# The output-projection tiles of a hybrid decoder block, each set one attention head earlier

## The chip, the cores and the metric

The kernel runs on the 8 cores of one Trainium2 chip. Each core takes one prompt of 2048 tokens and 64 sample tokens (16 sequences of 4) through both layers; the cores do not talk to each other. The metric is the device time of the slowest core in microseconds.

On each core five engines work side by side and meet only at semaphores: the tensor engine (PE, matmuls into eight PSUM banks of 128 x 512 f32), the vector engine (DVE), the scalar engine (ACT, activations), GpSimd (POOL, some elementwise work and most weight loads) and SP (the other transfers). Each engine takes its instructions in the order in which the program lists them.

## The reference

```python
def _layer(x, attn_fn, h0_re, h0_im, p):
    z = _rmsnorm(x, p['norm1_g']) @ p['w_in']
    q, k, v, u, g = jnp.split(z, [o1, o2, o3, o4], axis=-1)
    q = _rmsnorm(q.reshape(b, t, N_HEADS, HEAD_DIM), p['q_norm_g'])
    k = _rmsnorm(k.reshape(b, t, N_KV_HEADS, HEAD_DIM), p['k_norm_g'])
    attn, k_state, v_state = attn_fn(q, k, v, p['attn_sinks'])      # sliding window of 128, ALiBi, sinks
    ssm, h_re, h_im = _s5_branch(u, h0_re, h0_im, p)
    gates = jax.nn.sigmoid((g + p['b_gate']).astype(jnp.float32)).astype(x.dtype)
    g_attn, g_ssm = jnp.split(gates, 2, axis=-1)
    mixed = g_attn * (attn @ p['w_attn_o']) + g_ssm * (ssm @ p['w_ssm_o'])
    x = x + mixed @ p['w_out']                                       # the tiles that are moved
    hdn = jax.nn.relu(_rmsnorm(x, p['norm2_g']) @ p['w_up'])
    x = x + (hdn * hdn) @ p['w_down']
    return x, k_state, v_state, h_re, h_im
```

D_MODEL is 1024, there are 8 heads of 64 and 2 layers.

## The kernel before

The tokens of a core lie along the free dimension: X holds 8 x 128 rows of the model dimension by 2112 columns. They are worked on in four blocks: blocks 0 to 2 have 512 columns, block 3 has 576 (512 of the prompt and the 64 of the samples), in pieces of 256 and 320. A layer runs blocks 0 to 3 through the mixing part and then all columns through the feed-forward part.

The mixing part of a block, in the tensor engine's order (function block in pe_program):

1. key and query units: five projections (ten in block 3), each squared by ACT, summed by a small matmul (stat), brought to a root by ACT (L1172, L1174) and normed by DVE (L1428). The units take the banks 0, 1, 4, 5 in turn, so in blocks 1 and 2 bank 0 is last used by the fifth unit, in block 3 by unit 8 of 0 to 9.
2. scores of head 0, the projection of the values, the last stat, scores of head 1.
3. eight heads: values(h), scores(h + 2), and in blocks 1 to 3 one output-projection tile of the block before.
4. in block 3 the sample attention, then eight gate tiles with square sums of a later block, and the rest of the block (projections of both branches, the state-space part, the second gates).

An output-projection tile is a group of 8 matmuls (L660) that reads the mixed activations GA and writes bank i % 2. DVE adds it to the residual stream X; this is what frees the bank. The weights come in chunks of 512 KB into a ring of six slots, one chunk for two tiles.

Around a head h the engines do this, each in its own order:

- PE: values(h) waits for mask h on DVE; scores(h + 2) wait for the exponential of head h + 1, which frees their banks.
- ACT: exponential of head h + 2 (L1195), and between two of them the log and the exponential that make one head's denominator (L1229, L1231). After head 4's it also copies a state tile.
- DVE (all L1425): attention h (the product with the denominator), mask of head h + 2, residual of tile h, and then a part of the next block's norm (L1428, blocks 0 to 2) and of the state-space scan.

The lines of DVE's order, which the change leaves as they are, with filler(h) beginning with the residual of tile h:

```python
for h in range(8):
    attn(h)
    if h < 6:
        mask(h + 2)
    filler(h)
```

The wait for a bank is made by claim: it waits for the semaphore and the count under which the bank's last user was entered in occ. All waits of one engine stand in its instruction stream, so an instruction that waits holds up everything behind it on its engine.

Of the kernel before, what the change touches and what calls it, by code (L numbers as in the profile page):

```python
# [80 lines left out]
def subs_of(b):  # L81
    return [(0, 512)] if b < 3 else [(0, 256), (256, 320)]
# [187 lines left out]
def build_program():  # L270
# [41 lines left out]
    with stack:  # L312
# [3 lines left out]
        def sem(name):  # L316
            return stack.enter_context(nc.semaphore(name))
# [58 lines left out]
        GA, PT, Ma, Mb = (A2[k] for k in ("GA", "PT", "Ma", "Mb"))  # L376
# [131 lines left out]
        mix_done = sem("mix_done")  # L508
        mixd_done = sem("mixd_done")
        res_done = sem("res_done")  # L510
# [131 lines left out]
        def pe_program(pe):  # L642
            n, w = Count(), Waiter(pe)
            occ = {}

            def claim(bank):

                if bank in occ:
                    w.wait_ge(*occ[bank])

            def take():

                li = n.up("load") - 1
                w.wait_ge(w_in[li % RING], 16 * (li // RING + 1))
                return WR[li % RING]

            def group(out, pairs):
                m = len(pairs) - 1
                for i, (lh, rh) in enumerate(pairs):
                    mm = pe.matmul(out, lhsT=lh, rhs=rh, start=(i == 0), stop=(i == m))  # L660
                mm.then_inc(mm_done, 1)
                n.up("mm")

            def square_sums(piece, subs, banks):

                w.wait_ge(sq_done, n.up("sq"))
                for bank, (o, wd) in zip(banks, subs):
                    if piece == 0:
                        claim(bank)
                    mm = pe.matmul(PSUM[:, bank, 0:wd], lhsT=oned[:, :], rhs=SQ[piece % 2][:, o:o + wd], start=(piece == 0), stop=(piece == 7))  # L670
                mm.then_inc(mm_done, 1)
                n.up("mm")
                if piece == 7:
                    for bank in banks[:len(subs)]:
                        occ[bank] = (rs_ln, n.up("rs_ln"))

            def turn_bx(l, c, gi):

                w.wait_ge(tab_step, tab_mark["BX", l])
                w.wait_ge(ident_in, 16)  # L680
                bank = 7 - (4 * c + gi) % 2
                claim(bank)
                for i in range(4):
                    tr = pe.transpose(out=PSUM[:, bank, i * 128:(i + 1) * 128], in_=BXS[l][c][:, 4 * gi + i, :], identity=ident[:, :])
                tr.then_inc(bx_turned, 1)
                occ[bank] = (bm_out, n.up("bm"))

            def lag_table(l, part):

                w.wait_ge(tab_step, tab_mark["BX", l])  # L690
                w.wait_ge(tab_step, tab_mark["nC", l])
                if part == 0:
                    claim(7)
                for s in range(8 * part, 8 * part + 8):
                    for c in range(2):
                        mm = pe.matmul(PSUM[:, 7, 32 * s:32 * s + 32], lhsT=BXS[l][c][:, s, :], rhs=CD[:, c, 32 * s:32 * s + 32],  # L696
                                       start=(c == 0), stop=(c == 1))
                if part == 1:
                    mm.then_inc(k_lag, 1)
                    occ[7] = (tm_out, 10 * (l + 1))  # L700

            def ssm_x(b, gi):

                if gi == 0:
                    w.wait_ge(up_in, n.up("up", 128))
                    w.wait_ge(up_in2, n.at("up"))
                claim(6)
                claim(7)
                for i in range(4):
                    s = 4 * gi + i  # L710
                    pe.matmul(PSUM[:, 6, i * 128:(i + 1) * 128], lhsT=BM[:, 0, s, :], rhs=UP[:, s, 0:128], start=True, stop=True)
                    mm = pe.matmul(PSUM[:, 7, i * 128:(i + 1) * 128], lhsT=BM[:, 1, s, :], rhs=UP[:, s, 0:128], start=True, stop=True)
                mm.then_inc(x_done, 1)
                occ[6] = occ[7] = (xev_done, n.up("xev"))
# [35 lines left out]
            def scores(b, h, qk_base):  # L750
                i, rows = h // 2, slice(64 * (h % 2), 64 * (h % 2) + 64)
                ns = len(subs_of(b))
                w.wait_ge(qk_done, qk_base + ns * (i + 2))
                w.wait_ge(carried, 2 * n.at("blk") + 2)
                claim(2)
                claim(3)
                Sv = PSUM[:, 2:4, :].rearrange("p a (t c) -> p (a t) c", t=2)
                keys, qs = KT[rows, 128:640], R2[rows, i, 0:512]
                for t in range(3):
                    pe.matmul(Sv[:, t, :], lhsT=keys[:, 128 * t:128 * t + 128], rhs=qs[:, 128 * t:128 * t + 256], start=True, stop=True)  # L760
                pe.matmul(Sv[:, 3, 0:128], lhsT=keys[:, 384:512], rhs=qs[:, 384:512], start=True, stop=True)
                pe.matmul(Sv[:, 3, 128:256], lhsT=KT[rows, 0:128], rhs=qs[:, 0:128], start=True, stop=True).then_inc(s_done, 1)  # L762
                occ[2] = occ[3] = (exp_done, n.up("exp"))

            def values(h):
                hp_ = h % 2
                bank = 4 + hp_
                w.wait_ge(eb_done, n.up("eb"))
                w.wait_ge(v_out, n.at("v"))
                w.wait_ge(pool_up, 2 * (n.at("blk") // 4 + 1))  # L770
                claim(bank)
                out, Pt = PSUM[:, bank, :], PT[:, hp_, 0:1024].rearrange("p (t c) -> p t c", t=4)
                for t in (0, 2, 1):
                    pe.matmul(out[:, 128 * t:128 * t + 256], lhsT=VTO[:, 1 + t, hp_, :], rhs=Pt[:, t, :], start=(t == 0), stop=False)  # L774
                pe.matmul(out[:, 384:512], lhsT=VTO[:, 4, hp_, :], rhs=Pt[:, 3, 0:128], start=False, stop=False)
                pe.matmul(out[:, 0:128], lhsT=VTO[:, 0, hp_, :], rhs=Pt[:, 3, 128:256], start=False, stop=True).then_inc(pv_done, 1)
                occ[bank] = (at_done, n.up("at"))
# [31 lines left out]
            def weights(k):  # L809

                return take()[:, :].rearrange("p (k n) -> p k n", k=k)

            def cols(W, i, k, per):

                return W[:, k, (i % per) * 128:(i % per + 1) * 128]

            def dense(key, pairs, wd, name, sm):
                bank = BANK[key]
                claim(bank)
                group(PSUM[:, bank, 0:wd], pairs)  # L820
                occ[bank] = (sm, n.up(name))
# [10 lines left out]
            def block(l, b):  # L832
# [47 lines left out]

                Wo = None
                scores(b, 1, qk_base)
                for h in range(8):
                    values(h)
                    if h + 2 < 8:
                        scores(b, h + 2, qk_base)
                    if b > 0:
                        if h == 0:
                            w.wait_ge(mix_done, n.up("mix", 8))
                        if h % 2 == 0:  # L890
                            Wo = weights(8)
                        dense((b - 1, "out", h, 0), [(cols(Wo, h, k, 2), GA[:, k, 0:512]) for k in range(8)], 512, "res", res_done)
                    if h == 2 and not first:
                        ssm_x(b, 2)
                    if first and h < 4:
                        for piece in (2 * h, 2 * h + 1):
                            square_sums(piece, subs_of(1), [0])
                    if first and h < 2:
                        lag_table(l, h)
                    if first and h in (2, 3):  # L900
                        for gi in range(4):
                            turn_bx(l, h - 2, gi)
                    if first and h in (4, 5):
                        ssm_x(b, h - 4)
# [22 lines left out]
                for i in range(8):  # L927
                    if i % 4 == 0:
                        Wo = weights(4)
# [56 lines left out]
                if b == 3:  # L986
                    w.wait_ge(mix_done, n.up("mix", 8))
                    w.wait_ge(mixd_done, 8 * (l + 1))
                    for i in range(8):
                        if i % 2 == 0:  # L990
                            Wo = weights(8)
# [1301 lines left out]
```

## Time and profile before

| | us |
|---|---|
| median of 3 runs | 2000.06 |
| lowest and highest run | 1998.72, 2000.57 |
| the profiled execution, its own time | 2000.52 |
| its span on the slowest core, core 0 | 1999.4 |
| spans of the eight cores | 1990.1 to 1999.4 |
| mean granted TensorE clock, core by core | 0.960 to 0.963 |

The span goes from the first to the last instruction of a core; the device time is 1.1 us longer. In the page, PE is the engine's matmuls, PEld its weight loads, which run beside them, and L660 is the line of the helper that issues every dense group. In a timeline row the number in brackets is the time that the engine stood idle before the row, and behind the arrow stands what ended it.

### The profile page before, as it was taken

How to read it: one execution, taken by the hardware profiler on the slowest of the kernel's cores; microseconds unless marked ns; L12 is line 12 of the kernel's file. 1: busy time of each engine (PE TensorE's matmuls, PEld its weight loads, DVE VectorE, ACT ScalarE, POOL GpSimd, SP SyncE). 2: the span in 40 equal slices, each digit the busy share in tenths (PEclk: the TensorE clock that was granted, in tenths of full speed). 3: DMA queues.
4: the chain of work that ended last, by engine and by line, in shares of the span. 5: the costliest groups of instructions: out<-in, count | busy, mean ns of one | idle time of the engine just before them, and what ended most of it. 6: DMA issues, size and time to landing. Idle time of an engine off the chain costs nothing.

```text
span 1999.4 us, 33565 instructions; the slowest of 8 cores (1990.1 to 1999.4 us)
## 1 busy us (share of the span) xinstructions
PE 1788.9 (89%) x10716; PEld 1012.5 (51%) x10878; DVE 1180.2 (59%) x2256; ACT 743.5 (37%) x1258; POOL 618.8 (31%) x841
## 2 busy tenths in 40 slices
PE   4667898979899999999997889898888999999998
PEld 1532444546655555565554444444565555555554
DVE  6464867756685566734355768595567644443434
ACT  6552646455422211122226455554543111112111
POOL 3002323150333444333331241515123333333332
PEclk9578999998999999999997899999899999999999
DMA  9616844334372354644103343434437121222214
GB/s 237 163 28 136 233 127 120 117 101 122 89 148 43 54 84 65 95 74 75 43 22 85 92 130 106 136 107 120 104 113 125 22 35 30 43 43 43 43 22 174
DMA packets 83463, 187.38 MB, mean 94 GB/s; under 512 B 32608, under 2 KB 35808, under 8 KB 83232
## 3 DMA queue, kind: packets, MB, share of 16 engines
q0 software_dynamic: 43568, 143.85, 32.9%
q1 hardware_dynamic: 39728, 41.40, 7.1%
q8 instruction: 94, 1.54, 0.3%
q14 instruction: 73, 0.60, 0.1%
HBM read 214.17 MB, written 36.73 MB: 125 GB/s over the span
## 4 chain that ended last, share of the span: by engine, by line
PE 73%; DVE 10%; issue 6%; ACT 5%; DMA 2%; POOL 2%; SPq 1%; DVEq 0%; ACTq 0%; POOLq 0%
PE PS L660 64%; PE PS L670 1%; PE PS L696 1%; DVE a_Ma L1425 1%; PE PS L760 1%; ACT a_Xc L1060 1%; ACT a_PT L1195 1%; DVE a_GA L1425 1%; SPq L601 1%; DMA a_UY<-a_UP 1%; PE PS L774 1%; DVE X L1425 1%; POOL a_GA L2088 1%; DVE H L1425 1%; DVE a_Mb L1425 1%
## 5 line engine op out<-in xcount | busy, mean ns | idle before, releaser
L1425 DVE TENSOR_TENSOR X<-X,PS 128x512 f32<-128x512 f32 (+2 forms) x720 | 425.4, 593 | 467.6 <-PE PS L660 456.6
L660 PE MATMUL PS<-XN,wr 128*128 128x512 bf16 (+3 forms) x3485 | 637.9, 337 | 44.1 <-DVE XN L1428 14.4
L660 PEld LDWEIGHTS PS<-XN,wr 128*128 128x128 bf16 x3536 | 347.1, 99 | 289.8 <-issue 55.9
L660 PE MATMUL PS<-b_H,wr 128*128 128x512 bf16 (+1 forms) x2514 | 467.8, 342 | 10.2 <-DVE X L1425 7.7
L2108 POOL TENSOR_TENSOR b_H<-b_R 128x512 bf16<-128x512 bf16 (+1 forms) x320 | 295.1, 923 | 559.7 <-ACT b_R L1362 558.9
L1362 ACT ACTIVATE b_R<-PS 128x512 bf16<-128x512 f32 (+1 forms) x320 | 167.1, 522 | 736.2 <-PE PS L660 727.1
L660 PEld LDWEIGHTS PS<-b_H,wr 128*128 128x128 bf16 x2560 | 247.4, 98 | 220.0 <-issue 10.8
L2023 POOL DMA_DIRECT2D wr<-wab x154 | 82.4, 537 | 493.5 <-PE PS L660 289.3
L660 PE MATMUL PS<-b_XN,wr 128*128 128x512 bf16 x1006 | 223.5, 379 | 0.9
L660 PEld LDWEIGHTS PS<-b_XN,wr 128*128 128x128 bf16 x1024 | 100.1, 98 | 117.2
L660 PE MATMUL PS<-a_GA,wr 128*128 128x512 bf16 (+2 forms) x626 | 124.5, 349 | 4.9 <-DVE a_GA L1425 3.1
L660 PE MATMUL PS<-a_UY,wr 128*128 128x512 bf16 (+2 forms) x346 | 76.8, 368 | 21.0 <-DVE a_UY L1425 10.7
L2088 POOL TENSOR_TENSOR a_GA<-a_GA,a_RSq 128x512 bf16<-128x512 bf16 (+1 forms) x64 | 74.0, 1170 | 60.9 <-DVE a_RSq L1425 60.6
L1066 ACT ACTIVATE SQ<-X 128x512 bf16<-128x512 f32 (+1 forms) x128 | 79.6, 636 | 30.9 <-DVE X L1425 21.2
L660 PE MATMUL PS<-a_R,wr 128*128 128x512 bf16 (+2 forms) x443 | 77.4, 328 | 13.4 <-DVE a_GA L1425 9.3
L660 PEld LDWEIGHTS PS<-a_GA,wr 128*128 128x128 bf16 x640 | 60.0, 99 | 50.6 <-issue 9.0
L1637 DVE TENSOR_TENSOR_SCAN a_Xc<-MAGT,a_Ma 128x512 bf16<-128x512 f32 x64 | 83.5, 1308 | 3.4 <-DVE a_Ma L1425 0.3
L1428 DVE SCALAR_TENSOR_TENSOR XN<-X,par,RS 128x512 bf16<-128x512 f32 (+1 forms) x96 | 79.0, 850 | 0.3 <-DVE TS L1425 0.2
L670 PE MATMUL PS<-SQ,oned 128*128 128x512 bf16 (+2 forms) x144 | 46.4, 371 | 35.7 <-ACT SQ L1066 28.4
L1278 ACT ACTIVATE a_GA<-PS,par 128x512 bf16<-128x512 f32 (+1 forms) x80 | 48.8, 612 | 58.7 <-PE PS L660 58.0
L1195 ACT ACTIVATE a_PT<-PS 128x1024 bf16<-128x1024 f32 x64 | 65.3, 1020 | 2.3 <-PE PS L762 0.8
L760 PE MATMUL PS<-a_R,a_KT 64*128 64x256 bf16 x192 | 35.0, 293 | 33.8 <-ACT a_PT L1195 22.5
(214 smaller groups left out, 1820.2 us busy)
## 6 DMA issues: line engine op xcount, KB each, us to landing
wr<-wab POOLq DMA_DIRECT2D x154, 512.0 KB, 4.4
wr<-wf POOLq DMA_DIRECT2D x64, 512.0 KB, 6.9
wr<-wa POOLq DMA_DIRECT2D x22, 512.0 KB, 11.1
wab<-wr SPq DMA_DIRECT2D x22, 512.0 KB, 11.6
wab<-wa POOLq DMA_DIRECT2D x22, 512.0 KB, 6.5
yt<-X SPq DMA_DIRECT2D x3, 2048.0 KB, 8.7
X<-xt SPq DMA_DIRECT2D x2, 2048.0 KB, 32.2
X<-xt SPq DMA_DIRECT2D x1, 2304.0 KB, 20.6
```

Source lines behind the costliest of these rows:

```text
L660: mm = pe.matmul(out, lhsT=lh, rhs=rh, start=(i == 0), stop=(i == m))
L670: mm = pe.matmul(PSUM[:, bank, 0:wd], lhsT=oned[:, :], rhs=SQ[piece % 2][:, o:o + wd], start=(piece == 0), stop=(piece == 7))
L760: pe.matmul(Sv[:, t, :], lhsT=keys[:, 128 * t:128 * t + 128], rhs=qs[:, 128 * t:128 * t + 256], start=True, stop=True)
L1066: act.activation(out=SQ[piece % 2][:, 0:wd], in_=X[:, piece, c0:c0 + wd], func=AF.Square).then_inc(sq_done, 1)
L1195: act.activation(out=PT[:, h % 2, 0:1024], in_=PSUM[:, 2:4, :].rearrange("p a c -> p (a c)"), func=AF.Exp).then_inc(exp_done, 1)
L1362: act.activation(out=B["R%d" % (j % 2)][:, 0:wd], in_=PSUM[:, i % 3, 0:wd], func=AF.Relu).then_inc(relu_done, 1)
L1425: return dve.tensor_tensor(out=out, in0=a, in1=b, op=o)
L1428: return dve.scalar_tensor_tensor(out=out, in0=a, scalar=s, in1=b, op0=o0, op1=o1)
L1637: dve.tensor_tensor_scan(out=Xg[:, c, :], data0=mt, data1=Ma[:, c, :], initial=0.0, op0=ALU.mult, op1=ALU.add).then_inc(g_done, 1)
L2023: pool.dma_start(out=WR[li % RING][:, :], in_=src).then_inc(w_in[li % RING], 16)
L2088: pool.tensor_tensor(out=GA[:, i, o:o + wd], in0=GA[:, i, o:o + wd], in1=T[:, 0:wd], op=ALU.add).then_inc(mix_done, 1)
L2108: pool.tensor_tensor(out=B["H%d" % (x % 2)][:, j, 0:wd], in0=R[:, 0:wd], in1=R[:, 0:wd], op=ALU.mult).then_inc(hf_done, 1)
```

## The change

On the tensor engine every output-projection tile among the heads stands one head earlier. Tile 0 stands in front of the values of head 0, behind the scores of head 1; tile h + 1 stands where tile h stood, behind scores(h + 2); behind the values of head 7 there is no tile any more. The wait for the mixed activations and the waits for the weight chunks go with the tiles. Nothing is added or removed, and the other engines' programs are the same.

```diff
                 Wo = None
                 scores(b, 1, qk_base)
+
+                def out_tile(i, Wo):
+                    if i % 2 == 0:
+                        Wo = weights(8)
+                    dense((b - 1, "out", i, 0), [(cols(Wo, i, k, 2), GA[:, k, 0:512]) for k in range(8)], 512, "res", res_done)
+                    return Wo
+
+                if b > 0:
+                    w.wait_ge(mix_done, n.up("mix", 8))
+                    Wo = out_tile(0, Wo)
                 for h in range(8):
                     values(h)
                     if h + 2 < 8:
                         scores(b, h + 2, qk_base)
-                    if b > 0:
-                        if h == 0:
-                            w.wait_ge(mix_done, n.up("mix", 8))
-                        if h % 2 == 0:
-                            Wo = weights(8)
-                        dense((b - 1, "out", h, 0), [(cols(Wo, h, k, 2), GA[:, k, 0:512]) for k in range(8)], 512, "res", res_done)
+                    if b > 0 and h < 7:
+                        Wo = out_tile(h + 1, Wo)
```

The tensor engine's order from the scores of head 1 on, in block 1 of layer 0, before. L760 to L762 are scores, L774 to L776 values, L660 with a_GA an output-projection tile; in brackets stand the semaphores waited for: qk_done is the norm of a key or query unit, eb_done the mask, exp_done the exponential, res_done a residual.

```order
311 L760 MATMUL PS<-a_R,a_KT 128x256 [waits exp_done]
312 L760 MATMUL PS<-a_R,a_KT 128x256 x2
313 L761 MATMUL PS<-a_R,a_KT 128x128
314 L762 MATMUL PS<-a_R,a_KT 128x128
315 L774 MATMUL PS<-a_PT,a_VTO 128x256 [waits eb_done,v_out,rsq_ln]
316 L774 MATMUL PS<-a_PT,a_VTO 128x256 x2
317 L775 MATMUL PS<-a_PT,a_VTO 128x128
318 L776 MATMUL PS<-a_PT,a_VTO 128x128
319 L760 MATMUL PS<-a_R,a_KT 128x256 [waits exp_done]
```

The same place in the changed kernel:

```order
311 L760 MATMUL PS<-a_R,a_KT 128x256 [waits exp_done]
312 L760 MATMUL PS<-a_R,a_KT 128x256 x2
313 L761 MATMUL PS<-a_R,a_KT 128x128
314 L762 MATMUL PS<-a_R,a_KT 128x128
315 L660 MATMUL PS<-a_GA,wr 128x512 [waits mix_done,w_in5,qk_done]
316 L660 MATMUL PS<-a_GA,wr 128x512 x7
317 L774 MATMUL PS<-a_PT,a_VTO 128x256 [waits eb_done,v_out,rsq_ln]
318 L774 MATMUL PS<-a_PT,a_VTO 128x256 x2
```

Tile 0 with its wait for the last unit's norm stands ahead of values 0 and of the scores of head 2; it stood behind both.

The tensor engine around the values of head 2, same block, before: tile 1, values 2, scores of head 4, tile 2.

```order
333 L660 MATMUL PS<-a_GA,wr 128x512 x8
334 L774 MATMUL PS<-a_PT,a_VTO 128x256 [waits eb_done,at_done]
335 L774 MATMUL PS<-a_PT,a_VTO 128x256 x2
336 L775 MATMUL PS<-a_PT,a_VTO 128x128
337 L776 MATMUL PS<-a_PT,a_VTO 128x128
338 L760 MATMUL PS<-a_R,a_KT 128x256 [waits exp_done]
339 L760 MATMUL PS<-a_R,a_KT 128x256 x2
340 L761 MATMUL PS<-a_R,a_KT 128x128
341 L762 MATMUL PS<-a_R,a_KT 128x128
342 L660 MATMUL PS<-a_GA,wr 128x512 [waits w_in0,res_done]
```

In the changed kernel: tile 2, values 2, scores of head 4, tile 3.

```order
334 L660 MATMUL PS<-a_GA,wr 128x512 [waits w_in0,res_done]
335 L660 MATMUL PS<-a_GA,wr 128x512 x7
336 L774 MATMUL PS<-a_PT,a_VTO 128x256 [waits eb_done,at_done]
337 L774 MATMUL PS<-a_PT,a_VTO 128x256 x2
338 L775 MATMUL PS<-a_PT,a_VTO 128x128
339 L776 MATMUL PS<-a_PT,a_VTO 128x128
340 L760 MATMUL PS<-a_R,a_KT 128x256 [waits exp_done]
341 L760 MATMUL PS<-a_R,a_KT 128x256 x2
342 L761 MATMUL PS<-a_R,a_KT 128x128
343 L762 MATMUL PS<-a_R,a_KT 128x128
344 L660 MATMUL PS<-a_GA,wr 128x512 [waits res_done]
```

Tile 2, which waits for the residual of tile 0, has passed the values of head 2 and the scores of head 4.

## Rows read from the trace of the kernel before

**Rows 1.** The page, busy time by engine and the chain that ended last.

```profile
PE 1788.9 (89%) x10716; PEld 1012.5 (51%) x10878; DVE 1180.2 (59%) x2256; ACT 743.5 (37%) x1258; POOL 618.8 (31%) x841
...
PE 73%; DVE 10%; issue 6%; ACT 5%; DMA 2%; POOL 2%; SPq 1%; DVEq 0%; ACTq 0%; POOLq 0%
```

**Rows 2.** Values (L774), what ended PE's idle time: us, times.

```profile
  ACT a_RSq L1172: 2.7, 4
```

**Rows 3.** Timeline, layer 1, block 1: start us, us, engine, line, tiles, idle.

```profile
1186.60 0.50 PE L760 MATMUL PS<-a_R,a_KT 64*128 64x256 bf16 x3
...
1187.90 0.49 PE L774 MATMUL PS<-a_PT,a_VTO 128*128 128x256 bf16 x3 [0.69 <-ACT a_RSq L1172]
...
1188.58 0.75 DVE L1428 SCALAR_TENSOR_TENSOR a_R<-PS,par,a_RSq 128x512 bf16<-128x512 f32 x1 [1.17 <-ACT a_RSq L1174]
...
1189.53 0.48 PE L760 MATMUL PS<-a_R,a_KT 64*128 64x256 bf16 x3 [1.03 <-ACT a_PT L1195]
...
1191.79 0.49 PE L774 MATMUL PS<-a_PT,a_VTO 128*128 128x256 bf16 x3
```

**Rows 4.** Timeline, same stage: residual 0, values 2, residual 1.

```profile
1192.59 0.68 DVE L1425 TENSOR_TENSOR X<-X,PS 128x512 f32<-128x512 f32 x1
...
1194.61 0.49 PE L774 MATMUL PS<-a_PT,a_VTO 128*128 128x256 bf16 x3
...
1196.69 0.69 DVE L1425 TENSOR_TENSOR X<-X,PS 128x512 f32<-128x512 f32 x1
```

**Rows 5.** Timeline, same stage: values 3, scores of head 6, residual 3.

```profile
1197.87 0.49 PE L774 MATMUL PS<-a_PT,a_VTO 128*128 128x256 bf16 x3
...
1202.08 0.48 PE L760 MATMUL PS<-a_R,a_KT 64*128 64x256 bf16 x3 [0.79 <-ACT a_PT L1195]
...
1202.76 0.69 DVE L1425 TENSOR_TENSOR X<-X,PS 128x512 f32<-128x512 f32 x1
```

**Rows 6.** Timeline, same stage: from values 5 to values 7.

```profile
1204.34 0.49 PE L774 MATMUL PS<-a_PT,a_VTO 128*128 128x256 bf16 x3
...
1205.10 0.68 ACT L1229 ACTIVATE a_RSq<-PS,par 64x512 f32<-64x512 f32 x1 [0.69 <-PE PS L776]
...
1206.52 1.02 ACT L1195 ACTIVATE a_PT<-PS 128x1024 bf16<-128x1024 f32 x1
...
1207.60 1.89 PE L660 MATMUL PS<-a_GA,wr 128*128 128x512 bf16 x8
1207.65 0.69 DVE L1425 TENSOR_TENSOR a_PT<-a_PT,EB 128x1024 bf16<-128x1024 bf16 x1 [0.35 <-ACT a_PT L1195]
...
1208.37 0.69 DVE L1425 TENSOR_TENSOR X<-X,PS 128x512 f32<-128x512 f32 x1
...
1209.32 0.49 PE L774 MATMUL PS<-a_PT,a_VTO 128*128 128x256 bf16 x3
```

**Rows 7.** Timeline, same stage: attention 7.

```profile
1211.60 0.69 DVE L1425 TENSOR_TENSOR a_R<-PS,a_RSq 64x512 bf16<-64x512 f32 x1
```

**Rows 8.** Timeline, layer 0, block 3: unit 8, scores 2, residuals, sample part.

```profile
443.74 0.46 DVE L1428 SCALAR_TENSOR_TENSOR a_R<-PS,par,a_RSq 128x256 bf16<-128x256 f32 x1
...
448.20 0.48 PE L760 MATMUL PS<-a_R,a_KT 64*128 64x256 bf16 x3 [1.20 <-ACT a_PT L1195]
...
451.25 0.68 DVE L1425 TENSOR_TENSOR X<-X,PS 128x512 f32<-128x512 f32 x1
...
454.69 0.69 DVE L1425 TENSOR_TENSOR X<-X,PS 128x512 f32<-128x512 f32 x1
...
474.67 0.27 PE L799 MATMUL PS<-a_PT,a_VS 64*64 64x256 bf16 x1 [2.68 <-DVE a_PT L1425]
```

**Rows 9.** Windows: us, busy of PE, PEld, DVE, ACT, POOL, then clock.

```profile
226.00:229.00 3.00, 1.28 (x13) 0.90 (x11) 1.83 (x3) 2.88 (x6) 1.59 (x3) 1.00 1.02 240
229.00:232.60 3.60, 3.60 (x12) 1.30 (x11) 2.50 (x4) 1.93 (x3) 0.00 (x0) 0.53 1.04 223
1408.00:1411.00 3.00, 2.93 (x11) 1.30 (x11) 1.52 (x4) 1.03 (x2) 0.00 (x0) 0.64 1.05 210
```

## The prediction

> **What bounds the kernel now.** I read the page first: the tensor engine is busy 89% of the span and holds 73% of the chain that ended last [rows 1]. So time is won or lost where this engine stands still, and a wait added to it counts in full unless an earlier wait goes. Then I read the timeline of the stage in which the change lies, the eight heads of one block. It runs eight times, but only six times with projection tiles (blocks 1, 2 and 3 of both layers). I take layer 1, block 1, as the model of the four stages of blocks 1 and 2, and layer 0, block 3, for the two of block 3.
>
> In the model stage the tensor engine stands still three times: 0.69 us before the first values, 1.03 us before the scores of head 2 [rows 3], 0.79 us before the scores of head 6 [rows 5]. The first of them is there in all four stages of its kind: 2.7 us in 4 times [rows 2]. Between them it has no gap: values, scores and tile make 1194.61 - 1191.79 = 2.82 us a head [rows 3, 4], of which the tile is 1209.32 - 1207.60 = 1.72 [rows 6] and values with scores the other 1.10. In block 3 the gaps are 1.20 before the scores of head 2 [rows 8] and again the 0.79, which I take over from the model.
>
> **What the change moves.** Nothing is added or removed: 8 tiles of 8 matmuls in each of six stages stand one head earlier, tile 0 before values 0, tile h+1 where tile h stood. The weight waits go with them. Vector, scalar and GpSimd keep their order, and that is the point. On the vector engine the residual that empties tile h stands behind the masks of head h+2: attention h, mask h+2, residual h. Tile h+2 writes the same bank as tile h and so waits for residual h. Before, tile h+2 stood behind values h+2, and these need mask h+2 anyway, so the residual was just 0.7 us behind something already waited for and one tile's and one values' time had passed since. Now tile h+2 stands ahead of values h+2. Queued behind the waiting tile are values h+2 and scores h+4, for which the scalar engine waits.
>
> **The first tile, blocks 1 and 2.** Its bank 0 was last used by the fifth query/key unit, and is free when the norm of that unit has been written: 1188.58 + 0.75 = 1189.33 [rows 3]. I allow 0.1 us from a releaser's end to the start behind it, as from the exponential's end (1206.52 + 1.02 = 1207.54) to the mask at 1207.65 [rows 6]. The tensor engine arrives at 1187.90 - 0.69 = 1187.21. So tile 0 waits 1189.45 - 1187.21 = 2.24 us. The old waits of 0.69 and 1.03 pass under it and the tile. Net +0.52.
>
> **The first tile, block 3.** Bank 0 was last used by unit 8, normed at 443.74 [rows 8], two microseconds ahead. The tile starts at once and covers the 1.20. This is what the change can give: 1.20 us, twice.
>
> **The tiles behind a residual.** From values 5 to the end of residual 5 the chain is values, log, exponential of the denominator, exponential of head 7, mask 7, residual 5: 1208.37 + 0.69 - 1204.34 = 4.72 [rows 6], with the 0.1 4.82. The scalar engine takes the denominator of h before the exponential of h+2, so this holds for every h. The tensor engine alone would come from values h to the new place of tile h+2 in 2.82 + 1.10 = 3.92. Tile 2 therefore waits 0.90. Tile 7 has no scores in front of it: values 6 alone take 1207.60 - (1204.34 + 2.82) = 0.44, it arrives after 3.26 and waits 1.56. Tile 5 goes by values 3 and residual 3, with the state copy of the scalar engine between: 1202.76 + 0.69 - 1197.87 + 0.1 = 5.68 [rows 5], against 3.92 + 0.79 (the scores' wait, which stays) = 4.71, waits 0.97. Tile 3 goes by the vector engine, which between residual 0 and residual 1 has no idle time: 1196.69 + 0.69 - 1192.59 + 0.1 = 4.89 [rows 4]. Tile 2 starts 0.68 + 0.1 after residual 0 starts, and 2.82 later the engine is at tile 3: 3.60, waits 1.29. In block 3 there is no norm of the next block on the vector engine there: 454.69 + 0.69 - 451.25 + 0.1 = 4.23 [rows 8], waits 0.63. Tiles 1, 4 and 6 wait for nothing new: their chain is as long as tile 2's, and the wait of the tile before has given them that time.
>
> **The end of the stage, blocks 1 and 2.** Tile 7 no longer stands behind values 7 and no longer covers their denominator. The first square sum behind the first gate tile needs attention 7: 1211.60 + 0.69 - 1209.32 + 0.1 = 3.07 after values 7 start [rows 7], and the engine is there after 0.44 + 1.72 = 2.16, waits 0.91. In block 3 values 7 are followed by the sample part, whose wait of 2.68 [rows 8] hangs on its own scores; these move with values 7 and the wait stays as it is.
>
> **Weights, queues.** Each weight chunk is wanted one head earlier and its slot is free one tile earlier. No tile in these stages waited for a weight; the first head's tile ran as soon as the scores of head 2 were through [rows 3]. At nothing; if a chunk were late the bound is one head, 2.8 us, once. SP and GpSimd are passed by no moved instruction.
>
> **Sum.** Blocks 1 and 2: 2.24 + 0.90 + 1.29 + 0.97 + 0.79 + 1.56 + 0.91 = 8.66, less 0.69 + 1.03 + 0.79 = 2.51: +6.15, four times +24.6. Block 3: 0.90 + 0.63 + 0.97 + 0.79 + 1.56 = 4.85 less 1.20 + 0.79 = 1.99: +2.86, twice +5.7. Together +30.3. The clock: after the stretch from 226 with 1.28 us of matmuls in 3 us, the next 3.6 us had a granted clock of 0.53, near the lower level of 1.2 GHz, and tile 0 took twice its time [rows 9], that is 1.7 us more. The same stands at 1408 to 1411 at a clock of 0.64 [rows 9], the first tile of layer 1's block 3. There the gap ahead goes, so I take that one as gone: -1.7. In blocks 1 and 2 the gap before tile 0 is one of 2.24 in place of 0.69 and 1.03 with values between; I take as many low stretches as before. 30.3 - 1.7 = +28.6 on the profiled execution's 2000.52: 2029.1. The median of the runs shown lies 0.46 below that execution, so **2028.7**.
>
> **Rivals.**
> First, two banks are enough: the residual waits do not bind, as if residual h stood ahead of mask h+2. Left are tile 0, the scores and the square sum: 2.24 + 0.79 + 0.91 - 2.51 = +1.43, four times; 0.79 - 1.99 = -1.20, twice; +3.3 - 1.7 gives 2002, no change. For it: no tile waits for its bank now (the 2.82 a head has no gap). Against it: the order on the vector engine and the 4.82 against 3.92. The Trainium skill (Trace Analysis, Optimizing Tensor Performance) has this as its rule: independent groups should rotate through different banks so that one's evacuation runs under the next. These tiles do rotate over two. By the rule the time would be this rival's; by the rows the rotation is too short for an evacuation that is queued behind a mask.
> Second, faster: tile 0 fills every gap at the head of the stage. -(0.69 + 1.03) four times, -1.20 twice: -9.3, 1991. It needs bank 0 free at 1187.2, so before the norm; it decides otherwise from 0.5 us of lateness on, and the row shows 2.1.
> Third, half of it given back: vector and scalar work piled up behind the stage hides under waits that follow later. Only waits on things that the tensor engine does not feed could swallow a delay; if half did, +15, 2015. Against it: the releasers behind the stage are fed by it.
> Fourth, slower still: each tile 0 of blocks 1 and 2 runs at the lower clock, up to four times 1.7: 2033 to 2036. For it: the longer gap. The Trainium skill (Trace Analysis, Matmul Optimizations) says the engine scales with utilization, so matmuls should run back to back in batches; that speaks for this rival, with the price from rows 9.
>
> **Numbers.** Forecast 0.60, two banks enough 0.08, faster 0.05, half 0.12, slower still 0.12, the rest 0.03. The range is 2013 to 2036. This kernel's measurement tells about 0.2%, 4 us, from no change: faster 0.05, same 0.08, slower 0.87.
>
> **What would show it.** In the changed profile: tile 0 of blocks 1 and 2 starts 2.2 us late behind the norm line of the vector engine (L1428); tiles 2, 3, 5 and 7 start behind the residual (L1425 on X) with 0.9, 1.3, 1.0 and 1.6; values 0 no longer wait for the log, scores of head 2 for nothing; the first square sum waits for attention 7; values 0 to values 7 grows from 21.4 us (1187.90 to 1209.32) to about 25. In block 3 tile 0 follows the scores without a gap. The forecast is wrong if the tiles carry no wait on X, or if the stage grows as said and the span does not.

## The result, and the profile after

The changed kernel takes 2037.66 us (median of 5 runs), the kernel before 2000.06 (median of 5): a ratio of 1.0187, 95% interval 1.0172 to 1.0202. That is 37.6 us more, where 28.6 were forecast, and 1.7 us above the top of the range. Some executions, two of these five among them, ran in a slower state in which the cores of one die show a lower granted clock, and the ratios and intervals here and below leave them out. The profiled execution has a span of 2036.5 on its slowest core, core 1. Before, the slowest was core 0 with 1999.4, and core 1 took 1998.6 at a mean granted clock of 0.960. Core 1 is compared with core 1 below.

The page of the changed kernel: busy time by engine, the chain that ended last, and the group of the projection tiles (busy us, mean ns of one | idle before them, and what ended it).

```profile
PE 1813.0 (89%) x10878; PEld 1015.6 (50%) x10878; DVE 1178.1 (58%) x2256; ACT 743.6 (37%) x1258; POOL 619.1 (30%) x841
PE 71%; DVE 11%; issue 7%; ACT 6%; DMA 2%; SPq 1%; POOL 1%; DVEq 0%; ACTq 0%; POOLq 0%
L660 PE MATMUL PS<-a_GA,wr 128*128 128x512 bf16 (+2 forms) x640 | 131.4, 358 | 36.9 <-DVE X L1431 24.7
```

The group of the projection tiles before:

```profile
L660 PE MATMUL PS<-a_GA,wr 128*128 128x512 bf16 (+2 forms) x626 | 124.5, 349 | 4.9 <-DVE a_GA L1425 3.1
```

Against [rows 1] the share of busy time stays at 89% and the other engines do the same work. (Before, 162 of the 10,878 matmul records are missing, so the two busy times of the tensor engine cannot be subtracted.) New is what the last line of the changed page shows: the projection tiles now stand behind 36.9 us of idle time instead of 4.9. Of it 24.7 were ended by DVE's addition to X, the residual (L1425 before, L1431 now; the diff shifts lines by 6). The forecast for these four waits a stage was (0.90 + 1.29 + 0.97 + 1.56) x 4 + (0.90 + 0.63 + 0.97 + 1.56) x 2 = 27.0.

The six stages that hold the change, as windows of core 1. Each window runs from the scores of head 1 to the same place of the next block, that of block 3 into the feed-forward part. So it holds the heads and all that follows them in the block. Columns: window, length, busy us of PE, PEld, DVE, ACT, POOL, granted clock, DMA share, GB/s. Before:

```profile
224.00:330.10 106.10, 95.69 (x559) 48.10 (x559) 77.32 (x149) 57.97 (x88) 32.35 (x48) 0.98 0.50 141
330.10:444.40 114.30, 100.57 (x636) 56.21 (x636) 80.95 (x157) 62.11 (x111) 35.67 (x56) 0.97 0.38 113
444.40:587.60 143.20, 127.00 (x1026) 87.28 (x1026) 96.29 (x208) 67.00 (x118) 36.13 (x57) 0.94 0.53 121
1185.70:1290.40 104.70, 94.12 (x558) 47.53 (x557) 77.39 (x149) 57.97 (x87) 31.79 (x48) 1.00 0.41 121
1290.40:1403.40 113.00, 99.96 (x635) 56.17 (x634) 81.12 (x157) 61.87 (x111) 35.67 (x56) 0.97 0.40 114
1403.40:1546.80 143.40, 127.06 (x1026) 87.45 (x1026) 96.50 (x208) 67.15 (x119) 35.86 (x57) 0.94 0.54 118
```

After, the same stretches of the program:

```profile
221.20:335.10 113.90, 97.37 (x558) 48.70 (x557) 76.36 (x149) 57.92 (x87) 31.36 (x48) 0.97 0.46 133
335.10:459.40 124.30, 103.90 (x636) 57.05 (x635) 80.96 (x157) 62.05 (x111) 35.64 (x56) 0.95 0.36 104
459.40:603.70 144.30, 125.80 (x1026) 86.98 (x1026) 96.11 (x208) 67.03 (x118) 36.14 (x57) 0.95 0.51 126
1204.00:1318.70 114.70, 97.72 (x558) 48.48 (x557) 77.26 (x149) 57.95 (x87) 31.80 (x48) 0.97 0.37 111
1318.70:1441.20 122.50, 103.85 (x635) 57.44 (x634) 81.00 (x157) 61.93 (x111) 35.67 (x56) 0.94 0.37 105
1441.20:1585.60 144.40, 125.55 (x1027) 87.09 (x1026) 96.30 (x208) 67.05 (x118) 36.05 (x57) 0.95 0.48 118
```

Two things are to be seen. The four stages of blocks 1 and 2 grow by 7.8 to 10.0 us each, together from 438.1 to 475.4, that is +37.3; the two of block 3 grow by 1.1 and 1.0. And the granted clock falls in all of the first kind, while in block 3 it rises a little. At half clock the engine does half the work: the low stretch behind the gates, shown below, makes the same sixteen matmuls take 5.30 us instead of 3.61. So a stretch of length t with mean clock c holds 2 x (1 - c) x t at the lower level, and half of that is lost. With the unrounded clocks the four stages hold 17.1 us at the lower level before and 41.0 after. The difference of 23.9 costs 12.0 us, which leaves 25.3 that is not clock. The tensor engine's idle time in the four windows accounts for it: it grows by 24.8, from 47.8 to 72.6. In block 3 the low time goes from 34.2 to 27.4, a gain of 3.4, so 2.1 + 3.4 = 5.5 is not clock.

Where the 25.3 stand, in the timeline of the changed kernel, core 1, layer 1, block 1 (start us, busy us, engine, line, operands, idle before it and what ended it):

```profile
1206.01 0.75 DVE L1434 SCALAR_TENSOR_TENSOR a_R<-PS,par,a_RSq 128x512 bf16<-128x512 f32 x1 [1.17 <-ACT a_RSq L1180]
1206.90 1.89 PE L660 MATMUL PS<-a_GA,wr 128*128 128x512 bf16 x8 [2.26 <-DVE a_R L1434]
1208.62 0.49 PE L774 MATMUL PS<-a_PT,a_VTO 128*128 128x256 bf16 x3
...
1213.37 1.89 PE L660 MATMUL PS<-a_GA,wr 128*128 128x512 bf16 x8 [0.79 <-DVE X L1431]
...
1217.48 1.89 PE L660 MATMUL PS<-a_GA,wr 128*128 128x512 bf16 x8 [1.24 <-DVE X L1431]
...
1223.86 0.48 PE L760 MATMUL PS<-a_R,a_KT 64*128 64x256 bf16 x3 [0.79 <-ACT a_PT L1201]
1225.37 3.04 PE L660 MATMUL PS<-a_GA,wr 128*128 128x512 bf16 x8 [0.92 <-DVE X L1431]
1228.20 0.85 PE L774 MATMUL PS<-a_PT,a_VTO 128*128 128x256 bf16 x3
...
1233.53 1.89 PE L660 MATMUL PS<-a_GA,wr 128*128 128x512 bf16 x8 [1.38 <-DVE X L1431]
1235.25 0.49 PE L774 MATMUL PS<-a_PT,a_VTO 128*128 128x256 bf16 x3
...
1238.36 0.41 PE L670 MATMUL PS<-SQ,oned 128*128 128x256 bf16 x2 [0.78 <-DVE a_R L1431]
```

In order: tile 0 behind the norm, where [rows 3] had values 0; tile 2; tile 3; scores of head 6, as in [rows 5]; tile 5; tile 7; the first square sum. The two waits of 0.69 and 1.03 of [rows 3] are gone. From values 0 to values 7 the stage takes 1235.25 - 1208.62 = 26.6 us instead of 21.4. Tile 5 shows something else: 3.04 us for its eight matmuls instead of 1.89, and the values behind it 0.85 instead of 0.49. Windows of the changed kernel, core 1: ahead of and on that place, at tile 0 of layer 1's block 2, and at the first projection behind the gates:

```profile
1222.60:1226.00 3.40, 1.69 (x14) 0.99 (x12) 2.15 (x4) 3.26 (x5) 0.00 (x0) 0.99 0.13 54
1226.00:1229.40 3.40, 3.40 (x13) 1.51 (x12) 2.34 (x4) 0.19 (x1) 0.00 (x0) 0.50 0.00 0
1322.00:1325.40 3.40, 3.40 (x13) 1.41 (x11) 1.18 (x2) 0.00 (x0) 0.00 (x0) 0.57 0.86 349
1266.80:1270.20 3.40, 3.40 (x10) 1.14 (x9) 0.83 (x2) 0.60 (x1) 0.00 (x0) 0.52 0.24 98
```

In the first, 1.69 us of matmuls stand around the waits of 0.79 and 0.92; the next one runs at a clock of 0.50, which is the 1.2 GHz level. In the four stages of blocks 1 and 2 there are 5 low stretches before and 12 after, each some 3.4 us long. Both times one stands at tile 0 of each block 2 (in the third window above; 2.98 us for that tile in layer 0 before, 3.15 after), and two stand in the second half of the block 2 stages. New are four at tile 5, one in every stage, and three at the first projection behind the gates, some 41 us behind tile 5. There a wait of 2.06 us stands in both kernels. Layer 1, block 1, before:

```profile
1240.25 3.61 PE L660 MATMUL PS<-XN,wr 128*128 128x512 bf16 x16 [2.06 <-DVE a_GA L1425]
```

And after:

```profile
1265.99 5.30 PE L660 MATMUL PS<-XN,wr 128*128 128x512 bf16 x16 [2.06 <-DVE a_GA L1431]
```

The same sixteen matmuls behind the same wait take 3.61 us in the one and 5.30 in the other. So the gap alone does not decide. The other cores agree. In the 32 stages of blocks 1 and 2 of all eight cores, a low stretch stands at tile 5 in none before and in 27 after, at the first projection behind the gates in 3 and in 23, at tile 0 in 12 and in 14. Behind the new waits of tile 2 and tile 3 (0.79 and 1.24 or more) there is none in any of the 32.

Block 3 of layer 0, after:

```profile
469.87 1.89 PE L660 MATMUL PS<-a_GA,wr 128*128 128x512 bf16 x8 [0.58 <-DVE X L1431]
...
476.25 0.48 PE L760 MATMUL PS<-a_R,a_KT 64*128 64x256 bf16 x3 [0.79 <-ACT a_PT L1201]
477.76 2.95 PE L660 MATMUL PS<-a_GA,wr 128*128 128x512 bf16 x8 [0.92 <-DVE X L1431]
```

Tile 3 (the first line) waits 0.58 here; tile 2 waits 0.79 and tile 7 1.29, in layer 1 1.44. Here too tile 5 is slow (2.95), but behind the same waits it runs in 1.89 in layer 1. What block 3 loses there it more than wins back elsewhere: its low time fell.

### The profile page after: what moved, and what is told of

Same layout as the page of the kernel before. It is cut to its first block, busy times and chain, and to the rows that moved or that the text cites. A ratio compares the mean times of both kernels' runs of the same rounds, so it can differ in the third digit from the quotient of the medians.

```text
span 2036.5 us, 33727 instructions; the slowest of 8 cores (2026.2 to 2036.5 us)
## 1 busy us (share of the span) xinstructions
PE 1813.0 (89%) x10878; PEld 1015.6 (50%) x10878; DVE 1178.1 (58%) x2256; ACT 743.6 (37%) x1258; POOL 619.1 (30%) x841
## 4 chain that ended last, share of the span: by engine, by line
PE 71%; DVE 11%; issue 7%; ACT 6%; DMA 2%; SPq 1%; POOL 1%; DVEq 0%; ACTq 0%; POOLq 0%
PE PS L660 64%; DVE X L1431 2%; PE PS L670 1%; ACT a_PT L1201 1%; ACT a_RSq L1235 1%; DVE a_Ma L1431 1%; PE PS L696 1%; ACT a_Xc L1066 1%; DVE a_GA L1431 1%; DMA a_UY<-a_UP 1%; SPq L601 1%; POOL a_GA L2094 1%; DVE XN L1434 1%; DVE H L1431 1%; DVE a_Mb L1431 1%
## 5 line engine op out<-in xcount | busy, mean ns | idle before, releaser
L1431 DVE TENSOR_TENSOR X<-X,PS 128x512 f32<-128x512 f32 (+2 forms) x720 | 425.6, 594 | 464.5 <-PE PS L660 453.6
L660 PE MATMUL PS<-XN,wr 128*128 128x512 bf16 (+3 forms) x3536 | 648.9, 339 | 31.2 <-DVE XN L1434 12.6
L660 PEld LDWEIGHTS PS<-XN,wr 128*128 128x128 bf16 x3536 | 348.8, 100 | 287.6 <-issue 53.0
L660 PE MATMUL PS<-b_H,wr 128*128 128x512 bf16 (+1 forms) x2560 | 472.6, 343 | 7.8 <-DVE X L1431 7.7
L660 PEld LDWEIGHTS PS<-b_H,wr 128*128 128x128 bf16 x2560 | 247.6, 98 | 219.9 <-issue 10.8
L660 PE MATMUL PS<-b_XN,wr 128*128 128x512 bf16 x1024 | 226.7, 379 | 0.0
L660 PE MATMUL PS<-a_GA,wr 128*128 128x512 bf16 (+2 forms) x640 | 131.4, 358 | 36.9 <-DVE X L1431 24.7
L660 PEld LDWEIGHTS PS<-b_XN,wr 128*128 128x128 bf16 x1024 | 100.2, 98 | 117.2
L660 PEld LDWEIGHTS PS<-a_GA,wr 128*128 128x128 bf16 x640 | 60.4, 100 | 88.4 <-issue 49.4
L660 PE MATMUL PS<-a_UY,wr 128*128 128x512 bf16 (+2 forms) x352 | 77.9, 371 | 20.5 <-DVE a_UY L1431 10.7
L670 PE MATMUL PS<-SQ,oned 128*128 128x512 bf16 (+2 forms) x160 | 52.4, 375 | 42.8 <-ACT SQ L1072 34.2
L660 PE MATMUL PS<-a_R,wr 128*128 128x256 bf16 (+1 forms) x448 | 78.1, 329 | 12.8 <-DVE a_GA L1431 9.1
L1235 ACT ACTIVATE a_RSq<-PS,par 64x512 f32<-64x512 f32 x64 | 43.6, 682 | 88.0 <-PE PS L776 87.6
L1431 DVE TENSOR_TENSOR a_R<-PS,a_RSq 64x512 bf16<-64x512 f32 x64 | 44.0, 687 | 54.1 <-ACT a_RSq L1237 53.1
## 6 DMA issues: line engine op xcount, KB each, us to landing
X<-xt SPq DMA_DIRECT2D x2, 2048.0 KB, 33.6
```

The costliest lines, as they stand in the source:

```text
L1235: act.activation(out=LD, in_=PSUM[there, 4 + half, :], func=AF.Ln, bias=par[there, c:c + 1]).then_inc(den_ln, 1)
L1431: return dve.tensor_tensor(out=out, in0=a, in1=b, op=o)
```

## The experiments

The theory: on the vector engine residual h stands behind attention h and mask h+2, so with tiles one head earlier the tensor engine waits for it, and the low clock that follows some of these waits is the rest. Rivals are that the tiles themselves or tile 0's place cost the time, and that the clock would have fallen anyway. Each kernel ran beside the kernel before on the same chip (its median was 1999.99 for the first four experiments and 2000.77 for the last three). Where only two runs can be compared, both are given.

### The residual ahead of the mask

```diff
                 def filler(h):
-                    if b > 0:
-                        residual(b - 1, h)
...
                 for h in range(8):
+                    if b > 0:
+                        residual(b - 1, h)
                     attn(h)
                     if h < 6:
                         mask(h + 2)
```

> The changed kernel, with the vector engine's residual of tile h ahead of attention h and the mask of head h + 2. Chain theory (the residual queued behind the mask holds the tiles): the waits of tiles 2, 3, 5 and 7 on X vanish, 0.79 + 1.24 + 0.92 + 1.45 = 4.4 us a stage in blocks 1 and 2, 3.7 in block 3, and with them the low clock stretches in mid-stage; what stays is tile 0's 2.26, the scores' 0.79 and the square sum's 0.8 against 2.51 before: +1.3 four times, -1.2 twice, time 2001 to 2006. Rival (PSUM bank reuse or the order of tensor instructions as such costs the time, whatever stands on the vector engine): stays at 2030 or more.

2005.25 us, ratio to before 1.0023 (1.0012 to 1.0034). One edit on the vector engine, none on the tensor engine, and 32 of the 37.6 us are gone. The timeline of this kernel, core 2, layer 1, block 1 (tile 4, scores of head 6, first square sum):

```profile
1202.93 1.89 PE L660 MATMUL PS<-a_GA,wr 128*128 128x512 bf16 x8 [0.22 <-DVE X L1431]
...
1205.77 0.48 PE L760 MATMUL PS<-a_R,a_KT 64*128 64x256 bf16 x3 [0.52 <-ACT a_PT L1201]
...
1216.25 0.41 PE L670 MATMUL PS<-SQ,oned 128*128 128x256 bf16 x2 [0.80 <-DVE a_R L1431]
```

Tile 4 still waits for a residual, for 0.22 us, and the scores of head 6 wait about as much less than their 0.79. The square sum keeps its 0.80, as the forecast said it would in that case. As means of the eight cores the stages of blocks 1 and 2 stand 2.6 to 3.2 us above before (of which low clock is 1.4 each: 25.2 us of low time against 14.1) and those of block 3 stand 1.4 and 2.7 below. Of the fall against the changed kernel, the idle time of the six stages makes 25.6 us (means of the cores) and the clock 6.3 (12.7 us less at the lower level, half of it). The low stretches at tile 5 are gone in all 32 stages; those behind the gates are not, they stand in 27. The queue on the vector engine is shown as the cause of the tile waits; two banks are all but enough once the residual is not behind a mask.

### Tile 0 alone in front

The other tiles go back to where they stood.

```diff
-                    if b > 0 and h < 7:
-                        Wo = out_tile(h + 1, Wo)
+                    if b > 0 and h > 0:
+                        Wo = out_tile(h, Wo)
```

> The changed kernel, but only tile 0 stands early, tiles 1 to 7 as before the change. Chain theory: no tile waits for a residual; tile 0 waits 2.26 in blocks 1 and 2 in place of 0.69 and 1.03, values 2 may wait 0.2 for their mask: +0.5 to +0.8 four times, -1.0 twice, time 2000 to 2003. Rival (the first tile in front of the first values, which delays the whole head pipeline, is what costs): 2020 or more.

2018.37 and 2018.34 us: a miss by some 15 us, and close to the 2020 of the rival named beside it. The timeline, core 6, layer 1, block 1, shows what was overlooked (tile 0, values 0, values 1, scores of head 3):

```profile
1200.14 1.89 PE L660 MATMUL PS<-a_GA,wr 128*128 128x512 bf16 x8 [2.26 <-DVE a_R L1434]
1201.86 0.49 PE L774 MATMUL PS<-a_PT,a_VTO 128*128 128x256 bf16 x3
...
1202.94 0.50 PE L774 MATMUL PS<-a_PT,a_VTO 128*128 128x256 bf16 x3
...
1205.21 0.48 PE L760 MATMUL PS<-a_R,a_KT 64*128 64x256 bf16 x3 [1.66 <-ACT a_PT L1201]
```

With no tile between the scores of head 2 and values 1, the scores of head 3 meet the exponential of head 2 and wait 1.66. Per stage that is 2.26 + 1.66 + 0.79 - 2.51 = 2.2 and in four stages 8.8; the means of the cores give 9.0 after the clock is taken off. Another 8.3 is clock: 16.6 us more at the lower level. In 25 of the 32 stages a low stretch begins at tile 1, right behind the wait of 1.66; in the kernel before none begins there. So the tile cannot be moved out of its place without paying where it stood, and here too the clock takes as much as the waits.

### Block 3 alone

```diff
+                lead = b == 3
                 if b > 0:
                     w.wait_ge(mix_done, n.up("mix", 8))
-                    Wo = out_tile(0, Wo)
+                    if lead:
+                        Wo = out_tile(0, Wo)
...
-                    if b > 0 and h < 7:
-                        Wo = out_tile(h + 1, Wo)
+                    if b > 0 and not (lead and h == 7):
+                        Wo = out_tile(h + 1 if lead else h, Wo)
```

> The change in block 3 of both layers alone; blocks 1 and 2 as before. Chain theory: 0.79 + 0.58 + 0.92 + 1.44 + 0.79 - 1.99 = +2.5 twice, 2005, give or take a low clock stretch of 1.7 each. Rival (every stage costs a sixth of the 37.6): 2012.6.

2004.68 us, ratio 1.0022 (1.0012 to 1.0032), as the theory had it. The two stages stand 3.7 and 1.9 us above before (means of the cores). Block 3 has a small share in the 37.6; nearly all of it belongs to the four stages of blocks 1 and 2.

### Two of the waits filled with useless matmuls

All of the change stays. Three matmuls ahead of tile 5 and four ahead of tile 7 multiply ones by XN into bank 6, and nobody reads the result. They put work where the engine would wait, so only the clock can gain.

```diff
                     if b > 0 and h < 7:
+                        if h + 1 in {5: 3, 7: 4}:
+                            claim(6)
+                            for _ in range({5: 3, 7: 4}[h + 1]):
+                                pe.matmul(PSUM[:, 6, 0:512], lhsT=ones[:, :], rhs=XN[:, 0, 0:512], start=True, stop=True)
                         Wo = out_tile(h + 1, Wo)
```

> The changed kernel with useless matmuls added in two of the waits: three of 512 columns ahead of tile 5 (0.65 us in its 0.92 us wait) and four ahead of tile 7 (0.86 us in its 1.45), into a bank that is free there; their result is not used. Clock theory (about 10 of the 37.6 us come from low clock stretches that follow the two waits of 0.79 and 0.92 around the scores of head 6): the granted clock stays at 2.4 GHz there, 1.7 us less in each of the four stages, 2029 to 2033. Rival (the waits cost what they last and the clock nothing on the slowest core): 2037 to 2038; if the matmuls do not fit in the waits, more.

2032.73 us, ratio 1.0158 (1.0133 to 1.0184). Three of its four runs lie at 2030.5 to 2034.8, 3 to 7 us below the changed kernel, although work was added. The timeline of core 4, layer 1, block 1 (the useless matmuls, tile 5, tile 7), and under it a window over the heads:

```profile
1223.46 0.82 PE L901 MATMUL PS<-XN,ones 128*128 128x512 bf16 x3
...
1224.45 1.89 PE L660 MATMUL PS<-a_GA,wr 128*128 128x512 bf16 x7 [0.16 <-DVE X L1435]
...
1231.03 1.89 PE L660 MATMUL PS<-a_GA,wr 128*128 128x512 bf16 x8 [0.58 <-DVE X L1435]
```

```profile
1204.00:1237.00 33.00, 26.36 (x169) 14.59 (x173) 24.03 (x39) 21.38 (x29) 3.81 (x9) 1.00 0.35 112
```

Tile 5 runs in 1.89 us again, not 3.04, and the whole stretch is at a clock of 1.00. On all eight cores no stage has a low stretch at tile 5 any more, where 27 of 32 had one. In blocks 1 and 2 the time at the lower level is 20.9 us (mean of the cores) against 33.6 in the changed kernel and 14.1 before; half of the 12.7 between the first two is 6.4 us, and the mean span of the cores fell by 6.2. The waits in mid-stage bring the low clock, and the low clock costs on top of them.

### Tile 7 behind values 7 again

```diff
-                    if b > 0 and h < 7:
-                        Wo = out_tile(h + 1, Wo)
+                    if b > 0 and h != 6:
+                        Wo = out_tile(min(h + 1, 7), Wo)
```

> The changed kernel, but tile 7 stays behind the values of head 7. Chain theory: tile 7's wait for residual 5 (1.45) and the square sum's wait for attention 7 (0.78) go; values 7 come behind values 6 with no tile between and wait some 0.8 for mask 7: -1.4 us a stage in blocks 1 and 2, -0.6 in block 3, together -7: 2030 to 2032. Rival (the tail waits are paid by work that would be waited for anyway): 2037.

2028.47 and 2029.64 us, about 9 below the changed kernel and up to 1.5 below what was expected. On core 0, layer 1, block 1, values 7 and the first gate tile:

```profile
1228.71 0.49 PE L774 MATMUL PS<-a_PT,a_VTO 128*128 128x256 bf16 x3 [0.83 <-DVE a_PT L1431]
...
1231.17 1.89 PE L660 MATMUL PS<-XN,wr 128*128 128x512 bf16 x8
```

The waits of tile 7 and of the square sum are gone; values 7 wait 0.83 for their mask instead. In the mean of the cores the tensor engine's idle time falls by 6.0 us in the four stages and by 1.2 in the two, which is the 7 that was expected. The rest is clock: in blocks 1 and 2 the time at the lower level falls from 33.6 to 26.5 us. The low stretches at tile 5 stay, in 23 of 32 stages, while those behind the gates, where nothing was edited, fall from 23 to 6.

### Can the change be made to pay?

Block 3 alone, and there the residual ahead of the mask. Blocks 1 and 2 stay as in the kernel before. To the diff of the third experiment comes:

```diff
-                    if b > 0:
+                    if b > 0 and not (b == 3):
                         residual(b - 1, h)
...
                 for h in range(8):
+                    if b == 3:
+                        residual(b - 1, h)
                     attn(h)
```

> The change in block 3 alone, with the residual ahead of attention and mask there; blocks 1 and 2 as before the change. Chain theory: block 3 keeps the gain of its free first bank and has no residual wait: -1.2 to -1.4 us a stage, and one or two low clock stretches at tile 0 fewer, as in the run with residuals first (there block 3 took 1.4 and 2.7 us less than before): 1995.5 to 1998.5, faster than both. Rival (a tile ahead of the first values costs even with its bank free, the 1.4 and 2.7 come from where blocks 1 and 2 shifted the clock): 2000 or more.

1997.48 us, ratio 0.9986 (0.9959 to 1.0013), not to be told from before. The two stages do get shorter in the trace: 139.5 and 140.2 us against 141.2 and 142.2, means of the cores.

To this, in blocks 1 and 2, four useless matmuls ahead of the scores of head 2, where the engine waited 1.03 [rows 3]:

```diff
                     values(h)
+                    if h == 0 and b in (1, 2):
+                        claim(6)
+                        for _ in range(4):
+                            pe.matmul(PSUM[:, 6, 0:512], lhsT=ones[:, :], rhs=XN[:, 0, 0:512], start=True, stop=True)
                     if h + 2 < 8:
```

> As the run before, with four useless matmuls of 512 columns (0.86 us) in the 1.03 us wait ahead of the scores of head 2 in blocks 1 and 2, into a free bank. Clock theory: the low stretches at tile 0 of blocks 1 and 2 (12 among 32 stages in the eight cores' traces of before, 1.7 us each) go: 1 to 3 us less than without them, 1994 to 1996. Rival (low stretches at tile 0 come from something else or the slowest core does not gain): the same as without.

1995.41 us, ratio 0.9971 (0.9954 to 0.9989): 42 us below the changed kernel and some 5 below the kernel before (2 to 9 by the interval). On core 0, layer 1, block 1 (values 0, the useless matmuls, scores of head 2):

```profile
1189.53 0.49 PE L774 MATMUL PS<-a_PT,a_VTO 128*128 128x256 bf16 x3 [0.69 <-ACT a_RSq L1184]
1189.96 1.03 PE L900 MATMUL PS<-XN,ones 128*128 128x512 bf16 x4
...
1191.16 0.48 PE L760 MATMUL PS<-a_R,a_KT 64*128 64x256 bf16 x3 [0.17 <-ACT a_PT L1207]
```

The wait of 1.03 is filled but for 0.17. The low stretches at tile 0, in 13 of the 32 stages of the version without the useless matmuls, are all gone, but behind the gates there are 9 in place of 4. The time at the lower level in blocks 1 and 2 is 11.5 us against 14.0, worth 1.2 us. The four stages are no shorter for it (438.3 us against 438.2, means of the cores) and the runs don't separate the two versions, so what the filler adds stays open. The edits together beat the kernel before.

## Why the prediction missed

The direction and the mechanism of the waits held, the clock did not, and the median came out 9.0 us above the forecast. By steps:

- **Tile 0, blocks 1 and 2.** Forecast 2.24 behind the norm, measured 2.26. Right.
- **The tiles behind a residual.** Tile 2: 0.90 forecast, 0.79 measured. Tile 3: 1.29, 1.24 (up to 1.31 in the other stages). Tile 5: 0.97, 0.92. Tile 7: 1.56, 1.38 (1.23 to 1.45). In block 3 tile 3: 0.63, 0.58. Tiles 1, 4 and 6 wait for nothing, as said. In the model stage the terms are 0.05 to 0.2 us too large. That this is the queue on the vector engine, and not the tiles, is shown by moving the residual: 32 us gone.
- **Scores of head 6 and square sum.** 0.79 forecast, 0.79 measured; 0.91 forecast, 0.78 measured (1.04 in layer 0, block 2). Returning tile 7 to its place removed the last one together with tile 7's own wait.
- **The gains.** The waits of 0.69, 1.03 and (block 3) 1.20 are gone, as said. The weights came in time: cost nothing.
- **The sum of the waits.** In the model stage the measured waits make 2.26 + 0.79 + 1.24 + 0.79 + 0.92 + 1.38 + 0.78 = 8.16, less 2.51: +5.65, or 22.6 in four stages, with 24.6 forecast. The stages of core 1 grew by 25.3 without the clock, the mean of the eight cores by 24.5 (34.3, less half of 19.5). Read stage by stage on core 1, the waits named here make 23.0 of the 24.8 by which its idle time grew. The other 1.8 stand behind the heads, most of them in two waits, one for a transfer (layer 0, block 1) and one for the scalar engine (layer 1, block 1; 0.19 before). Block 3: 5.7 forecast, 5.5 measured on core 1 and 4.6 in the mean. Together 30.3 forecast, 30.8 measured. The two waits, in the timeline of core 1:

```profile
313.05 0.22 PE L711 MATMUL PS<-a_UP,BM 128*128 128x128 bf16 x1 [1.16 <-DMA a_UP<-a_R]
...
1286.83 1.46 PE L660 MATMUL PS<-a_UY,wr 128*128 128x512 bf16 x6 [1.05 <-ACT a_Xc L1321]
```

- **The clock: this is the step that failed.** "In blocks 1 and 2 ... I take as many low stretches as before", with one less in block 3, gave -1.7. Measured on core 1: +12.0 in blocks 1 and 2, -3.4 in block 3, together +8.6. The forecast's own price of 1.7 us for a low stretch holds: 12.0 is seven more of them. It was their number that was taken wrong. Four of the seven stand at tile 5, three behind the gates, where a gap that was there before now brings one. Over the whole span the eight cores had 14.6 us more at the lower level in the mean, worth 7.3, where a gain of 1.7 was forecast. I looked for the gap that brings one only at tile 0, the longest wait, and did not ask it of the waits that I had just forecast for mid-stage: 0.79 before the scores of head 6 and 0.97 before tile 5, with only values and scores and the tile of the head before around them. The three behind the gates could not be had from the forecast's waits at all.
- **The account.** 30.8 + 8.6 = 39.4 in the six stages; the rest of the span is 1.5 shorter; core 1 grew by 37.9. That is not the bad luck of one core: the mean span of the eight grew by 37.0, from 1995.7 to 2032.8, and seven of them by 35 to 42. Core 0 alone grew by 2026.2 - 1999.4 = 26.8, near the 28.6, with 155.8 us at the lower level in both kernels. It came to that by chance, for its stages of blocks 1 and 2 hold 13.7 us more at the lower level too, and other parts of it as much less.

**The rivals.** "Two banks are enough" (2002) falls as a forecast of this kernel; 24.7 us of waits on X stand in its page. Its condition, residual ahead of mask, was built and gave 2005.25: the rival's mechanism and nearly its price. The Trainium skill (Perfetto Trace Analysis, Optimizing Tensor Performance) wants independent groups to rotate through banks so that one's evacuation runs under the next. The changed kernel's tiles rotate over two, and four of them in a stage still wait 0.58 to 1.45 us on core 1; the order of the evacuations in their engine's queue decided. "Faster" (1991) falls at tile 0's 2.26. "Half given back" (2015) falls: the stages grew in full. "Slower still" (2033 to 2036) has the right price for a low stretch and the wrong place: on core 1 tile 0 runs slow in the two blocks 2 alone, where it did before, and in the two blocks 1 in 1.89 us, and on the eight cores 14 of 32 stages have a low stretch there where 12 had one; the new stretches stand at tile 5 and behind the gates.

The Trainium skill (Perfetto Trace Analysis, Matmul Optimizations) says the tensor engine scales its power with utilization and matmuls should run back to back. The trace agrees in the direction, and filling the waits with useless matmuls shows it: 3 to 7 us less for work that computes nothing.

## What to carry to other kernels

When matmul groups are moved earlier, follow each one's bank back to the instruction that empties it and look what stands ahead of that instruction on its own engine: moving that one ahead gave back 32 of the 37.6 us here. When waits are added to a tensor engine that was nearly always busy, price the clock for every place where two short waits stand close together, not only for the longest wait, and count the low stretches on all cores, as one core can show none of the loss. A group taken from a place where it covered something (the exponential behind the scores of head 2) must be replaced there.

## What the runs showed of the hardware

I had not expected the clock to fall without a long gap. No wait in front of the low stretch at tile 5 is longer than 0.92 us; the 3.4 us before it held 1.69 us of matmuls, and then the granted clock was 0.50. With three useless matmuls between the two waits (0.82 us of work) it stayed at 1.00. Nor does one gap always have one answer. The wait of 2.26 us at tile 0 brought no low stretch in the two blocks 1 of core 1 and one in each block 2; the wait of 2.06 behind the gates brought one in one stage of four before and in all four after, and over the eight cores of the nine kernels here in 3 to 27 of 32 stages, though it never was edited; tile 5 of block 3 ran slow in layer 0 and at full speed in layer 1, behind the same 0.79 and 0.92. What tells these cases apart was not tried and stays open. For a forecast it means that a change which shifts a stage in time can move low stretches at places that it doesn't touch, here three of seven.
